# A hybrid convolutional decoder layer: order of the units between GLU, depthwise convolution and LayerNorm, and where the convolution weights are built

### What is the reference?

```python
h = rmsnorm(x, g_mix)
z = einsum('btd,dc->btc', h, w_in)
b_gate, c_gate, v, glu_val, glu_gate = split(z, 5, axis=-1)
conv_a, new_a = causal_dwconv(c_gate * v, hist_a, conv_a_w)      # 3 taps
y_a = b_gate * conv_a
u_b = glu_val * sigmoid(glu_gate)
conv_b, new_b = causal_dwconv(u_b, hist_b, conv_b_w)             # 31 taps
y_b = silu(layernorm(conv_b + conv_b_bias, ln_b_g, ln_b_b))
x = x + einsum('btc,cd->btd', concatenate([y_a, y_b]), w_out)
h2 = rmsnorm(x, g_ffn)
f = silu(einsum('btd,df->btf', h2, w_gate)) * einsum('btd,df->btf', h2, w_up)
x = x + einsum('btf,fd->btd', f, w_down)
y = rmsnorm(x, g_final)
```

### What does the change do?

- In groups 1 and 2 the GLU units run slab by slab (both blocks of slab 0, then of slab 1, ...); group 0 keeps block 0 of three slabs first.
- TensorE's order between GLU and LayerNorm is C/V slabs 0 and 1, four convolutions in a row, C/V slabs 2 and 3, B 0. ScalarE and VectorE follow.
- `U4` has three buffers in place of two, `usm` four; `bcm` and `bcf` share one tensor to make room.
- VectorE builds three of the four convolution weights of each `j`, GpSimd the fourth (`q = 3`).
- The scaling of the outputs of the group before (`apply_out`) moves from the FFN to the GLU units.
- The first slab is loaded at the start, in four transfers, and the other three of the first round after the first block of X; the statistics of the second block run behind the first GLU unit instead of the second.

```diff
@@ -26,6 +26,7 @@
 NB = 2
 NT = 3
 NSQ = 4
+NU4 = 3
 
 P = 4
 NM = 9
@@ -84,9 +85,21 @@
     return g * PER_G + 14 + hf * 19 + 11 + dc
 
 
-def glu_units():
-
+def glu_units(g):
+
+    if g:
+        return [(j, bi) for j in range(4) for bi in range(NB)]
     return [(j, bi) for bi in range(NB) for j in range(3)] + [(3, bi) for bi in range(NB)]
+
+
+def u4_slot(g, j):
+    return (4 * g + j) % NU4
+
+
+def u4_before(g, j):
+
+    i = 4 * g + j - NU4
+    return (i // 4, i % 4) if i >= 0 else None
 
 
 def ffn_units(hf):
@@ -139,6 +152,8 @@
 
     + ["init_done", "h_done", "u_done", "us_done", "usnew_done", "wq_done", "cvhist_done", "cv_done", "ca_done",
        "cvsave_done", "lnv_done", "lnx_done", "ya_done", "x_done", "f_done", "o_done"]
+
+    + ["wbuild_done"]
 
     + ["par_in", "wc_in", "mask_in", "hist_a_in", "hist_b_out", "nbp_out", "nap_out", "nas_out"]
     + ["slab_in%d" % i for i in range(NSLOT)]
...
@@ -199,10 +214,10 @@
         cw_free = yfT[:, 8:11, :].rearrange("p c t -> p (c t)").rearrange("p (s m k) -> p s m k", s=2, m=NM)
 
         cw = [cw2[:, 0], cw2[:, 1], cw_free[:, 0], cw_free[:, 1]]
-        U4 = sb("U4", [128, 2, 4, HIST + 128 + NSEQ_S * SCOL], F32R)
+        U4 = sb("U4", [128, NU4, 4, HIST + 128 + NSEQ_S * SCOL], F32R)
         ust = sb("ust", [128, 4, TGMAX], F32R)
         us32 = sb("us32", [128, 2, 128])
-        usm = sb("usm", [128, 2, 128])
+        usm = sb("usm", [128, 4, 128])
         cvo = sb("cvo", [128, 2, 4, NMAX], F32R)
         cvos = sb("cvos", [128, 2, 4, 32], F32R)
         cvp = sb("cvp", [128, P, 1 + NMAX])
@@ -211,8 +226,8 @@
         sq = sb("sq", [128, NSQ, 384], F32R)
         tmp = sb("tmp", [128, NT, 384])
         bcr = sb("bcr", [128, TGMAX])
-        bcm = sb("bcm", [128, TGMAX])
-        bcf = sb("bcf", [128, TGMAX])
+
+        bcm = bcf = sb("bcm", [128, TGMAX])
         par = sb("par", [128, NPARAM])
         wc = sb("wct", [128, 16, NM, P])
         mask = sb("maskt", [128, 128])
...
@@ -336,19 +351,21 @@
                 last_g = g == NG - 1
                 h1 = lambda bi, kc: ("h", g, "n1", bi, kc)
                 h2 = lambda bi, kc: ("h", g, "n2", bi, kc)
-                for i, (j, bi) in enumerate(glu_units()):
+                for i, (j, bi) in enumerate(glu_units(g)):
                     glu(g, j, bi)
                     if i == 0 and g:
                         for b in range(NB):
                             stat(g - 1, "fin", 7, b)
-                    if i == 1 and g == 0:
+                    if i == 0 and g == 0:
                         for dc in range(8):
                             stat(0, "n1", dc, 1)
                 for j in range(4):
-                    conv(g, j)
                     for bi in range(NB):
                         unit(slab_cv(g, j), 0, 8, hT, g, "c", (g, j), bi, "ccopy", h1)
                         unit(slab_cv(g, j), 1, 8, hT, g, "v", (g, j), bi, "v_free", h1, free=(bi == NB - 1))
+                    if j == 1:
+                        for cj in range(4):
+                            conv(g, cj)
                 for j in range(4):
                     for bi in range(NB):
                         unit(slab_b(g, j // 2), j % 2, 8, hT, g, "b", (g, j), bi, "ya", h1, free=(j % 2 == 1 and bi == NB - 1))
@@ -424,8 +441,7 @@
                 w.wait_ge(*after("stat", g, which, 7, bi))
                 w.wait_ge(*after("eps"))
                 if which == "fin":
-                    if g:
-                        w.wait_ge(*after("o", g - 1, bi, 7))
+                    w.wait_ge(*after("lnx", g, bi, 3, 0))
                 elif which == "n1":
                     if g:
                         w.wait_ge(*after("h", g - 1, "n2", bi, 7))
@@ -476,7 +492,7 @@
                 n0, n1 = GROUPS[g][3][bi]
                 w.wait_ge(*after("ln1", g, bi))
                 if g:
-                    w.wait_ge(*after("lnx", g - 1, bi, 3, 0))
+                    w.wait_ge(*after("o", g - 1, bi, 7))
                 e.activation(bcm[:, n0:n1], ps[:, bank_of["ln1", g, bi], 0:n1 - n0], AF.Copy, scale=D / GW).then_inc(
                     sem["mean_done"], hit("mean_done", ("mean", g, bi)))
 
...
@@ -505,12 +521,14 @@
                         sem["sig_done"], hit("sig_done", ("sig", g, j, bi)))
                 table("natural_log_exp_and_others")
                 for j in range(4):
-                    conv_evict(g, j)
                     for bi, (n0, n1) in enumerate(GROUPS[g][3]):
                         w.wait_ge(*after("c", g, j, bi))
                         t = tmp_buffer("c", g, j, bi)
                         e.activation(tmp[:, t, 0:n1 - n0], ps[:, bank_of["c", g, j, bi], 0:n1 - n0], AF.Copy).then_inc(
                             sem["c_copied"], hit("c_copied", ("ccopy", g, j, bi)))
+                    if j == 1:
+                        for cj in range(4):
+                            conv_evict(g, cj)
                 for bi in range(NB):
                     for j in range(4):
                         ln_square(g, bi, j)
@@ -581,7 +599,7 @@
                 w.wait_ge(*after("mask_in"))
                 if j:
                     w.wait_ge(*after("conv", g, j - 1, q))
-                elif g and q >= 2:
+                elif g and q == 2:
                     w.wait_ge(*after("down", g - 1, 1, 7, NB - 1))
                 elif g:
                     w.wait_ge(*after("conv", g - 1, 3, q))
@@ -613,10 +631,10 @@
 
                 N = GROUPS[g][1]
                 w.wait_ge(*after("usm_in", g, j))
-                w.wait_ge(*after("conv", *((g, j - 2) if j >= 2 else (g - 1, j + 2)), 3))
+                w.wait_ge(*after("conv", *u4_before(g, j), 3))
                 w.wait_ge(*after("shist_in", g, j))
-                new = U4[:, j % 2, :, HIST + N:HIST + N + NSEQ_S * SCOL].rearrange("r q (s k) -> r q k s", k=SCOL)[:, :, HIST:SCOL, :]
-                e.tensor_copy(new, usm[:, j % 2, :].rearrange("r (q k s) -> r q k s", q=4, k=2)).then_inc(
+                new = U4[:, u4_slot(g, j), :, HIST + N:HIST + N + NSEQ_S * SCOL].rearrange("r q (s k) -> r q k s", k=SCOL)[:, :, HIST:SCOL, :]
+                e.tensor_copy(new, usm[:, j, :].rearrange("r (q k s) -> r q k s", q=4, k=2)).then_inc(
                     sem["usnew_done"], hit("usnew_done", ("usnew", g, j)))
 
             def short_conv(g, j):
@@ -738,23 +756,29 @@
             for g in range(NG):
                 last_g = g == NG - 1
                 Ts = GROUPS[g][2]
-                for i, (j, bi) in enumerate(glu_units()):
+                for i, (j, bi) in enumerate(glu_units(g)):
                     glu(g, j, bi)
                     if i == 1 and g == 0:
                         for dc in range(8):
                             apply_h(0, "n1", 1, dc)
-                    if 2 <= i < 6:
-                        build_conv_weights(g, 0, i - 2)
+                    if g and 2 <= i:
+                        for dc in range(3 * (i - 2), min(3 * (i - 1), 16)):
+                            apply_out(g - 1, dc // 8, dc % 8)
+                    if 3 <= i < 6:
+                        build_conv_weights(g, 0, i - 3)
                 if Ts:
                     place_new(g, 0)
                     place_new(g, 1)
                 for j in range(4):
-                    if j < 3:
-                        for q in range(4):
-                            build_conv_weights(g, j + 1, q)
-                    if Ts and j < 2:
-                        place_new(g, j + 2)
                     short_conv(g, j)
+                    if Ts and j == 0:
+                        place_new(g, 2)
+                    if j == 1:
+                        for cj in range(1, 4):
+                            for q in range(3):
+                                build_conv_weights(g, cj, q)
+                            if Ts and cj == 1:
+                                place_new(g, 3)
                 for bi in range(NB):
                     gate_a(g, 0, bi)
                 ln_var(g, 0)
@@ -783,9 +807,6 @@
                     for c, bi in ffn_units(hf):
                         if hf == 0 and c < HEAD and bi == 0:
                             continue
-                        if hf == 0 and g and 3 <= c < 7:
-                            for dc in range(2 * bi, 2 * bi + 2):
-                                apply_out(g - 1, (c - 3) // 2, 4 * ((c - 3) % 2) + dc)
                         gate_f(g, hf, c, bi)
                     for dc in range(8):
                         for bi in range(NB):
@@ -830,28 +851,46 @@
                 src = w8_d[i] if kind == "w8" else wd_d[i]
                 e.dma_start(out=wsl[:, n % NSLOT, 0:cols], in_=src).then_inc(sem[name], hit(name, ("slab_in", n), by=16))
 
+            def build_conv_weights(g, j, q):
+                w.wait_ge(*after("wc_in"))
+                w.wait_ge(*after("mask_in"))
+                if j:
+                    w.wait_ge(*after("conv", g, j - 1, q))
+                elif g:
+                    w.wait_ge(*after("down", g - 1, 1, 7, NB - 1))
```

(70 more changed lines are left out.)

### What did one profiled run look like?

The page is one execution under the profiler, slowest core; times in us unless marked ns, Lnnn a source line. Parts: engine busy times, 40 slices in busy tenths (PEclk is TensorE's granted clock), DMA queues, the critical chain, the costliest instruction groups (busy, mean ns, idle before and its releaser), DMA issues.

```text
span 943.1 us, 14750 instructions; the slowest of 8 cores (925.7 to 943.1 us)
## 1 busy us (share of the span) xinstructions
PE 858.2 (91%) x5136; PEld 842.4 (89%) x5136; DVE 386.8 (41%) x713; ACT 251.9 (27%) x509; POOL 86.0 (9%) x164
## 2 busy tenths in 40 slices
PE   3859699999999997899999999999598889999994
PEld 2759698999999997899899999999598889999994
DVE  2328564322211343578553221133368555222224
ACT  3212154110032323226411012233223541101122
POOL 1000000011100110000010110011010001111110
PEclk9879999999999999899999999999889899999998
DMA  9396685554755576664569765556977457976663
GB/s 240 98 269 172 190 242 178 179 165 154 240 179 165 154 227 198 198 200 136 179 189 325 237 232 183 169 162 216 270 170 190 113 178 218 321 234 238 228 192 112
DMA packets 77687, 187.21 MB, mean 199 GB/s; under 512 B 15904, under 2 KB 57504, under 8 KB 63776
## 3 DMA queue, kind: packets, MB, share of 16 engines
q0 software_dynamic: 24576, 149.17, 50.2%
q1 hardware_dynamic: 51408, 35.79, 13.7%
q10 hardware_dynamic: 1632, 1.31, 0.4%
HBM read 168.29 MB, written 18.68 MB: 198 GB/s over the span
## 4 chain that ended last, share of the span: by engine, by line
PE 79%; DMA 13%; issue 2%; DVE 2%; ACT 2%; SPq 1%; DVEq 0%; ACTq 0%; POOLq 0%
PE ps L294 70%; PE ps L312 5%; PE ps L282 3%; DMA U<-U_d 2%; DMA wsl<-w 2%; DMA U_d<-ust 2%; DMA usm<-us_out 1%; DMA us_out<-us 1%; DMA yfT<-V_d 1%; DMA VS_d<-cvos 1%; DMA yfT<-VS_d 1%; DMA X<-xpT 1%; PE ps L325 1%; DMA V_d<-cvo 1%; DVE X L575 1%
## 5 line engine op out<-in xcount | busy, mean ns | idle before, releaser
L294 PE MATMUL ps<-hT,wsl 128*128 128x384 f32 (+1 forms) x3072 | 525.3, 329 | 10.5 <-DMA wsl<-w 8.1
L294 PEld LDWEIGHTS ps<-hT,wsl 128*128 128x128 f32 x3072 | 512.7, 190 | 14.2 <-issue 13.8
L294 PE MATMUL ps<-yfT,wsl 128*128 128x384 f32 (+1 forms) x1440 | 252.5, 327 | 0.0
L294 PEld LDWEIGHTS ps<-yfT,wsl 128*128 128x128 f32 x1440 | 239.3, 188 | 0.2
L721 DVE TENSOR_TENSOR yfT<-ps,tmp 128x384 fp32r<-128x384 f32 (+1 forms) x132 | 70.7, 535 | 249.0 <-PE ps L294 248.9
L541 ACT ACTIVATE tmp<-ps 128x384 f32<-128x384 f32 (+1 forms) x132 | 62.3, 474 | 352.0 <-PE ps L294 352.0
L831 POOL DMA_DIRECT2D wsl<-w x108 | 57.4, 532 | 613.6 <-PE ps L294 605.1
L414 ACT ACTIVATE sq<-X 128x384 fp32r<-128x384 f32 (+1 forms) x144 | 71.3, 503 | 131.0 <-DVE X L727 67.1
L727 DVE TENSOR_TENSOR X<-X,ps 128x384 f32<-128x384 f32 x96 | 51.1, 532 | 114.8 <-PE ps L294 114.8
L282 PE MATMUL ps<-sq,ones 128*128 128x384 f32 (+1 forms) x144 | 50.1, 360 | 16.0 <-ACT sq L414 15.6
L312 PE MATMUL ps<-U,cw 128*128 128x192 f32 (+1 forms) x216 | 33.3, 317 | 31.5 <-DMA U<-U_d 20.6
(11 more groups left out here) (47 smaller groups left out, 263.1 us busy)
## 6 DMA issues: line engine op xcount, KB each, us to landing
wsl<-w POOLq DMA_DIRECT2D x108, 1024.0 KB, 6.3
wsl<-wd POOLq DMA_DIRECT2D x48, 704.0 KB, 4.9
X<-xpT SPq DMA_DIRECT2D x8, 768.0 KB, 17.4
ypT<-X SPq DMA_DIRECT2D x8, 768.0 KB, 14.4
U_d<-ust SPq DMA_DIRECT2D x8, 384.0 KB, 9.6
V_d<-cvo SPq DMA_DIRECT2D x8, 384.0 KB, 5.5
yfT<-V_d SPq DMA_DIRECT2D x8, 384.0 KB, 6.9
U<-U_d SPq DMA_DIRECT2D x4, 400.0 KB, 5.3
```

The costliest lines, as they stand in the source:

```text
L294: mm = e.matmul(ps[:, k, 0:n1 - n0], wsl[:, n % NSLOT, (kc * mw + m) * 128:(kc * mw + m + 1) * 128], src[:, kc, n0:n1], start=(kc == 0), s ...
```

### How long did it take before?

| | |
|---|---|
| time before, median of 3 runs | 945.69 us (941.51 to 946.63) |
| profiled execution, its own time | 944.64 us |
| span of its slowest core (core 3) | 943.1 us |
| spans of the 8 cores | 925.7 to 943.1 us |
| granted TensorE clock, mean of the 8 cores | 0.961 to 0.972 of full speed |
| TensorE matmul (PE) busy | 858.2 us, 91% of the span |
| VectorE (DVE) busy | 386.8 us, 41% |
| ScalarE (ACT) busy | 251.9 us, 27% |
| GpSimd (POOL) busy | 86.0 us, 9% |
| DMA packets of the weight queue | 50.2% of the time of 16 engines |
| first slab: TensorE idle before its first unit | 7.61 us, from 20.79 us back |

### What was predicted before the run?

TensorE was taken to bound the kernel; 54 + 3 us saved, minus 3 and 1.5 left uncovered and 12 of new waits, gave 40 us and a forecast of 906 us, between 892 and 926.

### Did it help?

The kernel now needs 1.1% less time.

The changed kernel takes 934.2 us (median of 4 runs, 931.89 to 936.15) against 946.16 us before: a ratio of 0.9892, 95% interval 0.9865 to 0.9919. It is faster by 12 us, or 1.1%, where 40 us were forecast. The profiled execution took 932.97 us, with spans of 921.0 to 931.4 us on the eight cores. In some executions further down the cores of one die were granted a lower clock than the others (0.86 against 0.96 in one of 998.18 us): times are medians of all executions, ratios leave these out.

The account below looks back on a forecast made before the run.

Parts of the forecast that it names:

- 1 to 2 us a group: Row of four convolutions: 4.3 us each against three VectorE builds, 4.1 us, after a short convolution; 1 to 2 us lost.
- My 3 us for GpSimd's build: Fourth convolution weight, built by GpSimd in the row: no profile row existed, so its time was estimated at 3 us.
- The waits to be covered: TensorE before first convolution and LayerNorm: 31.5 us idle, 7 slow clock, 13.8 before LayerNorm, some 2 behind; 54 us.
- of which I had left 3 us: Before LayerNorm: one more slab covers 5.7 of 8.49 us in group 0, all 5.32 in group 2; 3 us stay.
- 12 us for new waits: All groups: weight builds in the row, `place_new` in group 2 and DMA contention give back 12 us.
- 2.2 of slow clock: TensorE after the wait before the first convolution: matmuls run slowly, costing 2.2 to 2.5 us a group.
- the 4 to 5 us of `place_new`: Group 2, VectorE: `place_new` for the fourth convolution's `U4` stands ahead of the third's builds, costing 4 to 5 us.
- 1 to 2 us for the group: Group 0, before the first convolution: two C/V slabs cover the wait for `u` apart from 1 to 2 us.
- The early first slab: Start of the kernel: loading the first slab early gives 3 us, as X shares the DMA with it.

### Why was the prediction wrong?

**Main cause: the builds of the convolution weights, which had been hidden, came to lie in TensorE's path.** In the kernel before, the four builds for the next convolution, on VectorE, ran beside a C/V slab of 5.6 us on TensorE. With four convolutions in a row nothing lies between them, and a convolution of 4 us needs its four builds in that time. The change gives the fourth build to GpSimd, but the two engines do not build side by side: a VectorE build that meets one of GpSimd took up to 3.29 us instead of 1.35 us. So a row has nine builds of 1.35 us and three of 2.13 us one after another, 18.5 us, and they begin only behind VectorE's short convolution, 4.1 us into a row in which TensorE works 16 us. With all builds in the row left out the kernel took 915.71 us, a ratio of 0.9649 where the change has 0.9892: the builds cost 23 us of 946 (16 to 30), and that is the number that shows it; the forecast had 3 to 6 us for them. With all of them on VectorE it took 927.01 us, ratio 0.9784, so GpSimd's help costs about 10 of these 23 us (3 to 17 by the intervals; the row of group 1 alone went from 25.3 to 20.7 us).

**The step of the prediction that failed.** I priced the row at 4.3 us a convolution against 4.1 us of three builds, "1 to 2 us a group", by treating VectorE and GpSimd as independent and by leaving out the slow clock behind short stops. Measured on the row of group 1: 25.3 us with the builds, 16.1 us without them, so 9 us, of which three stops are 5.3 us and slow matmuls behind them most of the rest; in group 0 it was about 4 us (25.1 against 20.8, both on one chip, where the row still waited for `U` without the builds) and in group 2 9.5. My 3 us for GpSimd's build was not the fault: it took 2.13 us alone. What it did to the neighbour was.

**The waits to be covered.** Right in its mechanism: on the slowest core the stops of 11.15 us in group 0 and 9.42 us in group 1 before the first convolution are gone, and so are those of 8.49 and 5.32 us before LayerNorm, of which I had left 3 us. The size was too high. The 40 us forecast are what is left after 12 us for new waits; with those taken away it should have been some 50. With the builds out and `place_new` moved as well, the ratio was 0.9625, which is 35 us of 946. That this kernel's 906.17 us equal the forecast is chance: the forecast counted too much gain and subtracted waits that this kernel does not have, and the chip was one where the kernel before took 941.64 us. Only group 1 came out as counted, 75.5 us from GLU to output projection instead of 87.1, against 9.42 us of idle time and 2.2 of slow clock. In that kernel's trace the first convolution of group 0 still waited 5.24 us for `U`, LayerNorm in group 2 still waited 2.0 us, and the first unit began at 24.2 us, later than before.

**Group 2.** I put the 4 to 5 us of `place_new` at the third convolution, where VectorE waited 1.5 us and TensorE did not stop. The loss was ahead of it: on VectorE the first two `place_new` stood before the short convolutions and waited for the sample columns, so the banks of the C/V units that should cover this very wait were not emptied, and TensorE stopped 8.17 us. With `place_new` moved behind the short convolutions the stretch from GLU to output projection took 80.0 us instead of 90.2, and the time was 932.76 us, ratio 0.9818, against the change's 0.9892; the two intervals overlap.

**Group 0.** On the slowest core only the first `U` is covered. The second one's store took 11.87 us and its load another 16.05 us, and TensorE stopped 6.69 us before the second convolution, where I had 1 to 2 us for the group. Whether these transfers are slow because slabs are loaded beside them no run shows.

**The early first slab.** I had 3 us for it. On the slowest core the first unit began 1.0 us earlier (19.76 us against 20.79), but that core is the exception: on the seven others it began later, and the median of the eight went from 19.8 to 22.2 us. The wait for the slab is gone; in its place the statistics of X come later (their last matmuls before the unit at 16.41 us against 12.10 on the slowest core). That the slab, now loaded first, holds up X is the likely reason, but no run took it back alone.

**Elsewhere.** TensorE waits 4.7 us for slabs behind the convolutions, against 0.5 us before (the wait for the first slab aside). Holding back the stores and loads of X brought no gain (ratio 0.9966). Nor do these waits need GpSimd's builds, which stand in the queue that loads the slabs: with all builds of the row on VectorE the slowest core had none, but another core 5.6 us. The cause of this part is open. Two more parts of the change, the scaling of the outputs moved into the GLU units and the order of these units, were not taken back alone; what they are worth is not shown.

### What carries over to other kernels?

Before work is placed elsewhere to fill one wait, ask what it was hiding where it stood: here the C/V slabs between convolutions hid the builds of their weights. Two engines that take turns add up and do not halve: here nine builds of 1.35 us and three of 2.13 us on two engines took 18.8 us, and twelve on one engine 16.2. Price VectorE and GpSimd on two-input operations in SBUF as one queue. An engine that waits in program order for a late transfer holds back the very work that was moved ahead to cover the transfer. And look at all cores before one number is called a gain: the start was 1.0 us earlier on the slowest core and later on the seven others.

### What did the runs show of the hardware?

VectorE and GpSimd get in each other's way in other operations too. In the kernel with all builds of the row on VectorE, GpSimd still builds one weight near the start, from 25.75 to 27.87 us. VectorE is then at the eight instructions that scale X for the first GLU unit (`hT`, each with two tensors in SBUF): they took 6.21 us together, where the changed kernel's slowest core, on which GpSimd's build fell almost behind them, took 4.32, and TensorE stopped 1.76 us for them. With the row's builds left out and `place_new` moved it was the same, 6.19 us beside GpSimd's build.

The clock falls behind short stops too. TensorE stopped 1.56 and 1.98 us within 6 us in group 1 of the changed kernel. The windows after it (us; busy us and instructions of PE, PEld, DVE, ACT and POOL; granted clock, DMA share, GB/s):

```profile
370.00:376.00 6.00, 4.76 (x41) 4.59 (x39) 5.01 (x10) 1.70 (x5) 1.61 (x2) 1.00 1.01 265
376.00:382.00 6.00, 3.69 (x21) 3.58 (x22) 6.00 (x5) 0.61 (x2) 2.06 (x1) 0.80 0.69 206
382.00:385.00 3.00, 3.00 (x16) 3.00 (x16) 2.44 (x2) 0.65 (x2) 0.00 (x0) 0.50 0.00 0
```

At 382 us TensorE is busy throughout and runs at 0.50, the 1.2 GHz level; the 18 matmuls there take 4.04 us instead of 2.17. The two stops together cost 3.5 us, and the clock behind them about as much again. One stop can be enough: without GpSimd's builds a single one of 1.56 us was followed by the same 4.04 us on the slowest core, while on two other cores of that run the same stop of 1.56 us in group 1 was followed by none of it (18 matmuls in 2.23 us). What decides between the two no run shows.

The clock can also fall with no stop. In the kernel with all builds on VectorE, on its chip, the GLU units of group 1 show this window:

```profile
340.00:370.00 30.00, 30.00 (x161) 30.00 (x160) 19.67 (x32) 9.49 (x16) 4.08 (x6) 0.88 0.86 252
```

TensorE was busy 30 of 30 us, at a mean granted clock of 0.88. In the changed kernel the same window had 175 matmuls at 1.00. It goes by chip: from the first GLU unit of group 1 to the first convolution, two C/V slabs included, all cores of the four kernels on this chip took 34.4 to 37.0 us, and all cores of the changed kernel and of the two kernels on the other chip 33.7. What granted less there no run shows; it is a reason to compare kernels on one chip.
